# Moving the last square, the rewritten shifts, two stores and the picks of an eight-core block kernel

## The chip, the cores and the metric

The kernel runs on the 8 cores of one Trainium2 chip, with the same program on each core. The metric is the device time in microseconds of the slowest core. The program is written engine by engine: TensorE (PE), VectorE (DVE), ScalarE (ACT), GpSimd (POOL) and SyncE (SP) each have their own list of instructions, and semaphores tie the lists together.

## The reference, cut to what matters

The reference computes two blocks on a sequence of 1024 tokens with 1024 features. The first block is a layer with three mixers (mLSTM, differential attention, attention over a memory), a projection, a residual and an RMS norm. The second block is two layers; the change lies where its first layer begins:

```python
x = x + y                                  # end of the first block
x = rms_norm(x, final_g)
h = modulate(rms_norm(x, norm1_g), shift, scale)
u = h.reshape(bsz, seqlen, SSM_GROUPS, SSM_GROUP)
bu = einsum('blgh,gph->blgp', u, bbar)     # complex, 64 states per group
xs = associative_scan(...)                 # state_t = abar * state_(t-1) + bu_t
y = Re(C xs) + d * h                       # then GELU and a gated projection
```

## The kernel before, in words

Features lie on the partitions, 128 to a tile, so x is 8 tiles of 128x1024 (`x1`). All cores compute the whole sequence up to the states of the scan; behind it each core keeps only its own 128 tokens and 2 of halo (W = 130 columns, `xw`).

*Projection* (`project_out`, L1162 on). For each tile t of 8 TensorE makes two halves of 512 columns (L1323), VectorE adds them to x (L1281) and counts `added`, ScalarE squares the finished tile (L1237, `square`). Beside this ScalarE and VectorE make the "turn tables" (cosine and sine of the scan's phases) in PREP_PARTS = 8 parts: a generator gives one part per `next(side, None)`, called once per tile in ScalarE's loop. GpSimd stores each part (L1086) and counts `turns.out`. TensorE adds the squares of all tiles into the PSUM tile `two` (`total`, L1302, `add_square`); behind the loop stand add_square(6), select_x(0), add_square(7).

*Picks.* Every core runs the same program, so a core's own columns are picked by matmuls with 8 matrices, of which one is the identity and 7 are zero (`apart`, `select_x`, L1344): 8 matmuls for each tile, into `halves[0]` for tiles 0 to 2, `halves[1]` for 3 to 5, and `four` for 6 and 7. `selected` counts banks. ScalarE copies each bank to `xw` (`take_x`, L1553; x0, x1, x2). In the same way TensorE picks columns of the scan's inputs (`select_u`, L1470) and of its states (`select_states`, L1482).

*Norm and shift* (`state_space`). ScalarE computes Ln and Exp of the total (L1585, L1587, "ln" and "both"), which gives the reciprocal root for both norms. For each of 8 tiles VectorE multiplies x by gain and root (L1638, `scaled`, two buffers), and ScalarE adds the shift (L1547, `shift`) and reorders the 1024 tokens from (c, j) to (j, c), with j in 8 steps and c in 128. GpSimd stores the tile to DRAM (L1446, `h_d`), counted in `h_stored[k // 2]`. SyncE loads it back regrouped (L1406, `scan_u`): 8 loads of 128 KB for each of 4 passes, in pieces of 512 B. Pass r needs tiles 2r and 2r+1.

*Scan.* For each pass r TensorE makes inputs(r) from U and G into `four` (L1458) and select_u(r); VectorE makes products(r) with the tables (L1652 to L1660) and scans(r) (L1669), TensorE select_states(r), and VectorE back(r) (L1682, L1691), which gives the core's own states. VectorE clears their buffer z_w once (L1631), behind the wait for all turn tables. Two passes make a half: TensorE computes its output from inputs (L1492) and states (L1496); ScalarE copies it (L1570), TensorE transposes it (L1503, `turn_y`), and ScalarE takes the GELU (L1579, L1580, `AG`). The second half begins with waits for its loads (`out_landed`) and for `AG`, and with select_states(3). The tail (L2574) then does the gated projection and all later layers on the core's own columns.

What sets the order: each engine works through its list in order, so the written order of the calls is the order on the engine. SyncE's list here is tables(0); wait for all turn tables; U(0); tables(1); U(1); g(2); U(2); tables(2); U(3); g(3); tables(3); the outputs' weights; the tail's first weights. U(r) waits for `h_stored[r]`.

## Time and profile before

| | us |
|---|---|
| median of 2 runs | 1422.78 |
| the two runs | 1419.89, 1425.67 |
| profiled execution | 1420.13 |
| its span, core 7 | 1418.4 |
| spans of the eight cores | 1396.8 to 1418.4 |

The trace is that of core 7 unless a row says otherwise; times count from the start of the core's span. A row of the timeline gives start, duration, engine, line, operation, output and inputs, how many instructions are merged, and in brackets the idle time ahead of it with what ended it. SPq rows are the issuing of loads. A row of the stretches gives the stretch and its length, the busy time of PE, PEld (weight loads), DVE, ACT and POOL with their instructions, TensorE's granted clock (1.00 is full, 0.50 is half), the busy share of the DMA engines and GB/s. A row of groups gives line, engine, operation, names, sizes and count, busy time, mean ns of one, and idle time ahead.

### The profile page before, as it was taken

To read this page: it belongs to the slowest core of one execution; us is meant where nothing else is said; L and a number is where in the kernel's file an instruction comes from. 1 tells how busy PE (TensorE), PEld (TensorE's weight loads), DVE (VectorE), ACT (ScalarE), POOL (GpSimd) and SP (SyncE) were. 2 spreads that over 40 slices of the span, in tenths; PEclk is the share of its full clock that TensorE was granted. 3 is DMA by queue.
4 is the path that set the end of the run, shared out by engine and by line. 5 is a ranking of instruction groups with operands and counts; after the bars stand their busy time and mean duration, and the time that the engine had idled before them with its cause. 6 is when DMAs were issued, how large, how long until landed. Compare 5 with 4: busy or idle time off the path is not lost. (4 is left out here: it accounts for less than half of the span.)

```text
span 1418.4 us, 20382 instructions; the slowest of 8 cores (1396.8 to 1418.4 us)
## 1 busy us (share of the span) xinstructions
PE 1267.3 (89%) x8082; PEld 1072.2 (76%) x8082; DVE 771.2 (54%) x1565; ACT 511.7 (36%) x1011; POOL 82.6 (6%) x157
## 2 busy tenths in 40 slices
PE   5799989899987889999997699993788999999997
PEld 4677775777776657777766578883668999999997
DVE  3676873445686588778785466653781221152210
ACT  6532233455453234545565443327111211102111
POOL 0000000000000201111111100001000000000000
PEclk8899999999998999999999889997899999999999
DMA  7465660223556212222213485557995888888884
GB/s 226 140 179 186 206 198 15 90 74 105 189 182 227 72 60 66 79 79 64 79 49 123 119 273 168 167 182 208 181 357 187 286 288 284 290 293 282 293 285 156
DMA packets 79034, 247.77 MB, mean 175 GB/s; under 512 B 10198, under 2 KB 22358, under 8 KB 76760
## 3 DMA queue, kind: packets, MB, share of 16 engines
q1 hardware_dynamic: 68796, 215.00, 48.1%
q0 software_dynamic: 10144, 31.47, 6.9%
q8 instruction: 65, 1.06, 0.3%
q14 instruction: 29, 0.24, 0.1%
HBM read 222.83 MB, written 27.79 MB: 177 GB/s over the span
## 5 line engine op out<-in xcount | busy, mean ns | idle before, releaser
L233 PE MATMUL half<-hH,wH 128*128 128x512 f32 x576 | 241.9, 420 | 15.4 <-ACTq L585 5.0
L233 PE MATMUL half<-hH,wL 128*128 128x512 f32 x576 | 231.1, 401 | 0.0
L233 PE MATMUL half<-hL,wH 128*128 128x512 f32 x576 | 230.4, 400 | 0.0
L2574 PE MATMUL tail_acc<-tail_h,tail_ring 128*128 128x131 f32 (+1 forms) x1792 | 202.0, 274 | 0.0
L2574 PEld LDWEIGHTS tail_acc<-tail_h,tail_ring 128*128 128x128 f32 x1792 | 201.5, 190 | 0.0
L233 PEld LDWEIGHTS half<-hH,wH 128*128 128x128 f32 x576 | 112.6, 195 | 42.9 <-issue 18.7
L233 PEld LDWEIGHTS half<-hH,wL 128*128 128x128 f32 x576 | 111.4, 193 | 25.1
L233 PEld LDWEIGHTS half<-hL,wH 128*128 128x128 f32 x576 | 112.5, 195 | 22.8 <-issue 1.2
L2536 DVE TENSOR_TENSOR tail_scaled<-tail_acc,tail_rstd 128x131 f32<-128x131 f32 (+3 forms) x112 | 32.9, 294 | 126.1 <-PE tail_acc L2574 125.4
L2574 PE MATMUL tail_acc<-tail_g,tail_ring 128*128 128x128 f32 (+1 forms) x832 | 96.4, 275 | 0.0
L2574 PEld LDWEIGHTS tail_acc<-tail_g,tail_ring 128*128 128x128 f32 x832 | 94.7, 191 | 0.0
L159 DVE TENSOR_TENSOR wL<-w_stage,wH 128x1024 fp32r<-128x1024 f32 x44 | 53.7, 1223 | 51.5 <-ACT wH L154 51.0
L2196 ACT ACTIVATE diff_p<-four,diff_max 128x128 f32<-128x128 f32 (+7 forms) x64 | 46.9, 738 | 83.9 <-DVE diff_max L2255 83.9
L1323 PE MATMUL four<-out_mixH,out_wH 128*128 128x512 f32 x144 | 59.5, 413 | 8.9 <-DVE out_mixL L1152 8.9
L2612 ACT ACTIVATE tail_gate<-tail_scaled 128x130 f32<-128x130 f32 (+1 forms) x44 | 17.7, 403 | 130.8 <-DVE tail_scaled L2536 130.8
L1323 PE MATMUL four<-out_mixL,out_wH 128*128 128x512 f32 x144 | 57.4, 398 | 0.0
L1323 PE MATMUL four<-out_mixH,out_wL 128*128 128x512 f32 x144 | 57.3, 398 | 0.0
L2652 DVE SCALAR_TENSOR_TENSOR x_own<-tail_acc,mods,x_own 128x128 f32<-128x128 f32 (+1 forms) x24 | 8.4, 352 | 87.3 <-PE tail_acc L2574 87.3
L154 ACT ACTIVATE wH<-w_stage 128x1024 fp32r<-128x1024 f32 x44 | 46.4, 1056 | 23.9 <-DMA w_stage<-in_w_in 22.4
L363 DVE SCALAR_TENSOR_TENSOR y_mlstm<-y_mlstm,c_rows 128x1024 f32<-128x1024 f32 x42 | 49.5, 1219 | 0.2 <-DMA y_mlstm<-in_w_ada 0.2
L1458 PE MATMUL four<-scan_u,scan_g 128*64 128x128 f32 x256 | 20.0, 330 | 31.9 <-DMA scan_u<-s_in 25.2
L2253 DVE TENSOR_REDUCE diff_max<-four 128x1 f32<-128x128 f32 (+7 forms) x64 | 45.2, 747 | 0.0
(390 smaller groups left out, 2182.8 us busy)
## 6 DMA issues: line engine op xcount, KB each, us to landing
tail_ring<-in_w_ffn_in SPq DMA_DIRECT2D x88, 512.0 KB, 4.8
y_mlstm<-in_w_ada SPq DMA_DIRECT2D x42, 512.0 KB, 5.8
w_stage<-in_w_in SPq DMA_DIRECT2D x36, 512.0 KB, 4.2
tail_ring<-in_w_ffn_out SPq DMA_DIRECT2D x32, 512.0 KB, 5.0
y_mem<-in_w_ada SPq DMA_DIRECT2D x30, 512.0 KB, 5.1
out_w_ada<-in_w_ada SPq DMA_DIRECT2D x24, 512.0 KB, 5.6
tail_ring<-in_conv_w_in SPq DMA_DIRECT2D x24, 512.0 KB, 5.2
tail_ring<-in_ssm_w_out SPq DMA_DIRECT2D x16, 512.0 KB, 11.7
```

Of the source, the lines that this page charges most:

```text
L154: act.activation(self.wH[:, t % 2, :], self.stage[:, t % 2, :], ACT.Copy).then_inc(self.hi, 1)
L159: dve.tensor_tensor(self.wL[:, t % 2, :], self.stage[:, t % 2, :], self.wH[:, t % 2, :].bitcast(F32), ALU.subtract).then_inc(self.lo, 1)
L233: last = pe.matmul(bank(n, c0, c1), w[:, b, k * P:(k + 1) * P], s["rhs"](x, k)[:, c0:c1], start=(k == 0 and w is self.wH and x == 0), stop ...
L363: dve.scalar_tensor_tensor(out=w, in0=w, scalar=1.0, in1=cB[:, :], op0=ALU.mult, op1=ALU.mult, accum_out=mods[:, n:n + 1]).then_inc(self.s ...
L1323: last = pe.matmul(banks[n % HALVES], w[:, t % 2, k * P:(k + 1) * P], x[k][:, b * BANK:(b + 1) * BANK], start=(i == 0 and x is mixH and w ...
L1458: last = pe.matmul(accV[i][e * HALF:(e + 1) * HALF, q * P:(q + 1) * P], G[r][:, i, q * P + e * HALF:q * P + (e + 1) * HALF], U[r][:, 2 * q ...
L2196: act.activation(pr[:, i % 2, m, 0:n], sc[m][:, 0:n], ACT.Exp, scale=SCALE, bias=mx[:, m:m + 1], accum_out=rs[:, m:m + 1]).then_inc(A.sem, 1)
L2253: dve.reduce_max(mx[:, m:m + 1], sc[m][:, 0:n], AX.X).then_inc(V.sem, 1)
L2536: dve.tensor_tensor(scaled[b][:, m % 2, c0:width], sums(name)[:, c0:width], rstd[:, c0:width], ALU.mult).then_inc(sem_, 1)
L2574: last = pe.matmul(acc[t % NACC][:, s["c0"]:c1], ring[:, n % RING, j * P:(j + 1) * P], s["rhs"][:, k, s["c0"]:c1], start=(k == 0), stop=(k ...
L2612: act.activation(gate[:, i % 2, c0:W], scaled[0][:, i % 2, c0:W], ACT.Silu, bias=scaled[0][:, i % 2, W:W1]).then_inc(ffn_a[n].sem, 1)
L2652: dve.scalar_tensor_tensor(out=xw[:, m, c0:W], in0=sums(name)[:, c0:W], scalar=mods[:, g:g + 1], in1=xw[:, m, c0:W], op0=ALU.mult, op1=ALU ...
```

## The change

ScalarE's square of the last tile stands ahead of the rest of the generator and of the warm-up of Ln. TensorE picks one tile ahead of the last total and two behind it; tiles 3 to 5 follow, and tiles 6 and 7 after Ln has read the total, in the total's own bank. The first scan inputs no longer wait for x2 but for the last addition. The shifts go through the tokens in the order (j, c), so the output is written contiguously and the input is read with a step of 8 elements. SyncE stores tiles 0 and 1, GpSimd tiles 2 to 7, and SyncE's wait for all turn tables is gone. VectorE clears z_w behind the scaled tiles instead of ahead of them. select_states(3) stands behind the first half's products and ahead of turn_y(0).

```diff
--- before.py
+++ after.py
@@ -1256,10 +1256,10 @@
             if t:
                 square(t - 1)
             next(side, None)
+        square(KD - 1)
         for _ in side:
             pass
         act.activation(p.idle[:, :], eps[:, 0:1], ACT.Ln)
-        square(KD - 1)
 
     @block.vector
     def _(dve):
@@ -1326,24 +1326,27 @@
         add_square(KD - 2)
         select_x(pe, p, env, 0)
         add_square(KD - 1)
+        select_x(pe, p, env, 1, 2)
 
 
 X_BANKS = ((0, 3), (3, 6), (6, 8))
 
 
-def select_x(pe, p, env, n):
-
-    banks = (env["halves"][0][:, :], env["halves"][1][:, :], env["four"][:, 0:BANK])
-    k0, k1 = X_BANKS[n]
+def select_x(pe, p, env, *tiles):
+
+    banks = (env["halves"][0][:, :], env["halves"][1][:, :], env["two"][:, 0:BANK])
     pe.wait_ge(p.picked, CORES)
-    pe.wait_ge(p.added, 2 * KD if n == len(X_BANKS) - 1 else 2 * KD - 4 + n)
-    for k in range(k0, k1):
+    for k in tiles:
+        n, (k0, k1) = next((n, b) for n, b in enumerate(X_BANKS) if b[0] <= k < b[1])
+        if k == k0:
+            pe.wait_ge(p.added, 2 * KD if n == len(X_BANKS) - 1 else 2 * KD - 4 + n)
         for c in (*range(1, CORES), 0):
             h0 = 0 if c else HALO
             o = (k - k0) * W
             last = pe.matmul(banks[n][:, o + h0:o + W], p.apart[:, c, :], p.x1[:, k, c * OWN + h0 - HALO:(c + 1) * OWN],
                              start=(c == 1), stop=(c == 0))
-    last.then_inc(p.selected, 1)
+        if k == k1 - 1:
+            last.then_inc(p.selected, 1)
 
 
 def state_space(nc, a, env, block):
@@ -1390,6 +1393,9 @@
     B = Steps(sem("scan_back"), ["m0", "m1", "m2", "m3", "re0", "re1", "im0", "im1"])
     x_scaled = sem("scan_x_own_scaled")
 
+    def store(eng, k):
+        eng.dma_start(env["h_d"][k * P:(k + 1) * P].rearrange("p n c -> p (n c)"), shifted[k // 4][:, k % 4, :]).then_inc(h_stored[k // KT], 16)
+
     @block.sync
     def _(sp):
         def g(r):
@@ -1416,7 +1422,9 @@
         sp.wait_ge(env["modulation"].summed, env["modulation"].n)
         tables(0)
         sp.wait_ge(p.done, 2 * KD)
-        sp.wait_ge(turns.out, 16 * PREP_PARTS)
+        for k in range(KT):
+            sp.wait_ge(*NA.after(f"shift{k}"))
+            store(sp, k)
         inputs(0)
         tables(1)
         inputs(1)
@@ -1441,14 +1449,16 @@
 
     @block.gpsimd
     def _(pool):
-        for k in range(KD):
+        for k in range(KT, KD):
             pool.wait_ge(*NA.after(f"shift{k}"))
-            pool.dma_start(env["h_d"][k * P:(k + 1) * P].rearrange("p n c -> p (n c)"), shifted[k // 4][:, k % 4, :]).then_inc(h_stored[k // KT], 16)
+            store(pool, k)
 
     @block.tensor
     def _(pe):
         def inputs(r):
             pe.wait_ge(in_landed[r], ALL_IN)
+            if not r:
+                pe.wait_ge(p.added, 2 * KD)
             if r:
 
                 pe.wait_ge(*V.after("p3", r - 1))
@@ -1503,10 +1513,11 @@
                     last = pe.transpose(accY[b][:, j % 4 * P:(j % 4 + 1) * P], Y[:, j, :, :].rearrange("p i h -> p (i h)"), ident[:, :])
                 last.then_inc(TY, 1)
 
-        select_x(pe, p, env, 1)
-        select_x(pe, p, env, 2)
+        select_x(pe, p, env, 3, 4, 5)
+        pe.wait_ge(*NA.after("ln"))
+        select_x(pe, p, env, 6, 7)
+        inputs(0)
         pe.wait_ge(*NA.after("x2"))
-        inputs(0)
         select_u(0)
         pe.wait_ge(*NA.after("square"))
         for k in range(KD):
@@ -1529,7 +1540,6 @@
             if half:
 
                 pe.wait_ge(AG, 3)
-                select_states(3)
             pe.wait_ge(*B.after("im1", 2 * half + 1))
             for i in range(KD):
                 for s in range(SLOTS):
@@ -1538,13 +1548,15 @@
                     for s in range(SLOTS):
                         last = from_states(half, s, i, part)
             last.then_inc(TY, 1)
+            if not half:
+                select_states(3)
             turn_y(half)
 
     @block.scalar
     def _(act):
         def shift(k):
             act.wait_ge(*NV.after(f"scaled{k}"))
-            act.activation(by_step(shifted[k // 4][:, k % 4, :]), xs[:, k % 2, :].rearrange("p (c j) -> p c j", j=STEP), ACT.Identity,
+            act.activation(shifted[k // 4][:, k % 4, :].rearrange("p (j c) -> p j c", j=STEP), xs[:, k % 2, :].rearrange("p (c j) -> p j c", j=STEP), ACT.Identity,
                            bias=mods[:, k:k + 1]).then_inc(NA.sem, 1)
 
         def take_x(n, bank):
@@ -1593,7 +1605,7 @@
         take_x(1, accY[1])
         shift(6)
         shift(7)
-        take_x(2, env["four"])
+        take_x(2, total)
         act.wait_ge(*NA.after("x2"))
         act.activation(sq_w[:, :, :], xw[:, :, :], ACT.Square).then_inc(NA.sem, 1)
         decays(0)
@@ -1627,8 +1639,6 @@
         dve.wait_ge(*NV.after("gain0"))
         dve.tensor_tensor(gg[:, :], gain[:, 0:KD], col[:, f0:f0 + KD], ALU.mult).then_inc(NV.sem, 1)
         dve.memset(eps2[:, :], EPS * EPS).then_inc(NV.sem, 1)
-        dve.wait_ge(turns.out, 16 * PREP_PARTS)
-        dve.memset(z_w[:, :, :, :, :, :], 0.0).then_inc(zeroed, 1)
         dve.wait_ge(*NA.after("both"))
         dve.wait_ge(*NV.after("gains"))
         for k in range(KD):
@@ -1640,6 +1650,8 @@
         for b in range(2):
             dve.wait_ge(*NA.after(f"x{b}"))
             dve.memset(accY[b][:, :], 0.0).then_inc(zeroed, 1)
+        dve.wait_ge(turns.out, 16 * PREP_PARTS)
+        dve.memset(z_w[:, :, :, :, :, :], 0.0).then_inc(zeroed, 1)
 
         def products(r):
             cs, sn = (tab[r][:, :, i, 0:TAB_ALL] for i in range(2))
```

## Rows read from the trace of the kernel before

**Rows 1.** The cores: span and mean granted clock.

```profile
core 7: 1418.4 us, clock 0.955
```

**Rows 2.** The chain that ended last, where it begins: start, us, what.

```profile
1080.82 7.40 PE tail_acc L2574 x64
```

**Rows 3.** Stretches of 5 us, core 7.

```profile
970.00:975.00 5.00, 0.67 (x6) 0.47 (x5) 3.85 (x3) 5.00 (x3) 1.17 (x3) 0.79 0.26 105
975.00:980.00 5.00, 0.00 (x0) 0.00 (x0) 2.93 (x3) 5.00 (x6) 1.58 (x4) 0.50 0.95 277
...
1020.00:1025.00 5.00, 0.00 (x0) 0.00 (x0) 4.70 (x12) 0.00 (x0) 0.00 (x0) 0.91 1.18 150
```

**Rows 4.** Timeline of ACT, from the last square to x2.

```profile
957.13 1.28 ACT L1261 ACT_TABLE_LOAD   x1
...
958.53 1.13 ACT L1237 ACTIVATE out_square<-x,out_weight 128x1024 f32<-128x1024 f32 x1
961.79 1.11 ACT L1585 ACTIVATE norm_both<-two,norm_eps 128x1024 f32<-128x1024 f32 x1 [2.12 <-issue]
...
964.22 1.06 ACT L1587 ACTIVATE norm_both<-norm_both 128x1024 f32<-128x1024 f32 x1
967.85 7.65 ACT L1547 ACTIVATE norm_shifted_a<-norm_scaled,mods 128x1024 f32<-128x1024 f32 x4 [2.58 <-DVE norm_scaled L1638]
...
983.44 0.42 ACT L1553 ACTIVATE x_own<-four 128x260 f32<-128x260 f32 x1
```

**Rows 5.** Timeline of PE, picks and the last total.

```profile
953.18 5.54 PE L1344 MATMUL half<-x,pick_apart 128*128 128x130 f32 x48
959.72 1.98 PE L1302 MATMUL two<-out_square,ones 128*128 128x512 f32 x4 [1.00 <-ACT out_square L1237]
...
966.91 3.75 PE L1344 MATMUL four<-x,pick_apart 128*128 128x130 f32 x32
```

**Rows 6.** Timeline of DVE, clearing z_w and the first scaled tiles.

```profile
965.77 0.96 DVE L1631 MEMSET scan_states_apart<- 128x1088 f32 x1 [8.12 <-DMA prepared_tables<-turns_tables]
966.65 2.35 DVE L1638 SCALAR_TENSOR_TENSOR norm_scaled<-x,norm_gains,norm_both 128x1024 f32<-128x1024 f32 x2
```

**Rows 7.** Timeline of PE in the scan: what ended its waits.

```profile
994.84 6.31 PE L1458 MATMUL four<-scan_u,scan_g 128*64 128x128 f32 x64 [24.18 <-DMA scan_u<-s_in]
...
1025.75 6.22 PE L1458 MATMUL four<-scan_u,scan_g 128*64 128x128 f32 x64 [6.78 <-DMA scan_tables<-prepared_tables]
...
1063.81 6.16 PE L1482 MATMUL two<-scan_states,pick_apart 128*128 128x272 f32 x16 [3.88 <-DVE scan_states L1669]
```

**Rows 8.** Groups by form: the shifts, and two reductions of VectorE.

```profile
L2253 DVE TENSOR_REDUCE diff_max<-four 128x1 f32<-128x128 f32 x8 | 1.9, 280 | 0.0
L916 DVE TENSOR_REDUCE prep_same_feature<-ident 128x16 f32<-128x128 f32 x1 | 0.4, 373 | 0.0
...
L1547 ACT ACTIVATE norm_shifted_a<-norm_scaled,mods 128x1024 f32<-128x1024 f32 x4 | 7.6, 2058 | 2.6 <-DVE norm_scaled L1638 2.6
```

**Rows 9.** Timeline of POOL, the first stores of h.

```profile
970.26 0.53 POOL L1446 DMA_DIRECT2D s_in<-norm_shifted_a  x1 [12.32 <-ACT norm_shifted_a L1547]
974.36 1.06 POOL L1446 DMA_DIRECT2D s_in<-norm_shifted_a  x2 [3.57 <-ACT norm_shifted_a L1547]
```

**Rows 10.** Timeline of SP, the first two U loads.

```profile
977.49 5.22 SPq L1406 DMA_DIRECT2D scan_u<-s_in  x8
...
983.46 15.19 SPq L1406 DMA_DIRECT2D scan_u<-s_in  x8
```

**Rows 11.** POOL's stores of h, L1446: from issue to landing.

```profile
DMA to landing us min/median/max: 2.9/7.0/10.8
```

**Rows 12.** Timeline of ACT and DVE around the last pick.

```profile
1060.25 0.17 ACT L1580 ACTIVATE s_y_own<-half 128x8 f32<-128x8 f32 x1
...
1070.95 1.27 DVE L1691 TENSOR_TENSOR scan_states_apart<-scan_products 64x136 f32<-64x136 f32 x4
```

**Rows 13.** Timeline of PE of core 1, the last pick.

```profile
1054.24 5.98 PE L1482 MATMUL two<-scan_states,pick_apart 128*128 128x272 f32 x16 [5.22 <-DMA scan_ca<-prepared_ca]
```

## The prediction

> **What bounds the kernel now.** I read the cores first: the profiled execution takes 1420.13 us, core 7 has the longest span, 1418.4 us [rows 1]. The 1.7 us around it I leave alone. The page's chain that ended last goes back without a gap to 1080.8 us of core 7 and is matmuls of the tail; the change doesn't touch the tail, so what counts is when the tail's first matmul can start, 1080.82 us [rows 2].
>
> Next, the stretches of 5 us. From 975 us on the 16 DMA engines are busy all the time (0.95 and more), and at the end of that load with few bytes to show for it, 150 GB/s, because the scan's inputs come back from DRAM in pieces of 512 B. But between 970 and 975 us they are busy for 0.26 of the time [rows 3]. So the stage is a queue of transfers that starts late. What sets its start is a chain: last square, total of the squares, Ln and Exp for 1/rms, scaled tile, shifted tile, store, and reload as U.
>
> **The change part by part.** (1) *Last square first.* "Ahead of the turn tables" is not what happens. The loop calls the tables' generator eight times and there are eight parts, so nothing is left when the moved square comes; ACT has issued part 8 already. The square only passes ACT's warm-up, a table load of 1.28 us and an operation of one column: it can start at 957.13 instead of 958.53 [rows 4], 1.40 us earlier. TensorE waits for it: the last total's matmuls start at 959.72, just when the square is done, and Ln starts when they end [rows 5, 4]. Table load and warm-up take 1.5 us and now lie beside the 1.98 us of these matmuls, so Ln and Exp come 1.40 us earlier, and Exp ends at 963.88 instead of 965.28 [rows 4].
>
> (2) *The zeroing of z_w behind the scaled tiles.* VectorE waited until 965.77 for the last stored turn table and then cleared for 0.96 us; the first scaled tile began at 966.65 [rows 6]. It now begins right behind Exp, at 963.9: parts 1 and 2 together give 2.75 us. The memset moves to about 982 us, ahead of products that don't start before 990; that hides it. If this cover were gone it would cost 0.96 us.
>
> (3) *Picks.* The count of matmuls is the same. TensorE now picks one tile (of three, 5.54 us) before the last total, so it stops near 955.0 and waits 3.2 us instead of 1.0 [rows 5]. The other seven tiles take 7 x 1.85 = 12.9 us and end near 973.2 instead of 970.7 [rows 5]. ACT copies tiles 3 to 5 only behind shift 5, so nothing waits for that. Tiles 6 and 7 go into the total's bank, free after Ln; the first products lose their wait for x2, worth nothing: x2 is there at 983.9 [rows 4] and their data at 994.84 [rows 7]. What the longer stop may cost is the clock. In the stretch 970 to 975 the granted clock is 0.79, which is 2.1 us at half (1.2 GHz instead of 2.4), so it fell 2.2 us after the matmuls ended; in 1020 to 1025 it is 0.91 [rows 3], a fall at 1024.1, 5.1 us after TensorE stopped [rows 7]. Bounds for part 3 are 0 and 2.0 us (the total's four matmuls at half clock); I take 0.
>
> (4) *Shifts.* Eight operations of 128x1024. Before, they read in order and write with a step of 512 B: 2.05 us each [rows 8], 1.9 from start to start [rows 4]. Both sides in order cost 1.06 us (Exp, the same engine and size [rows 4]). The new form writes in order and reads with a step of 32 B, which no row of ACT shows in SBUF. The nearest is one of VectorE: a reduction of 128 elements read with a step of 64 B takes 373 ns, one in order 280 ns [rows 8], or 0.73 ns more per element; over 1024 elements that is 0.75 us, and 1.06 + 0.75 = 1.8 us. So the ends are 1.06 and 2.05 us, and I take the old 1.9: the price changes sides. The two shifts of pass 0 then end at 963.9 + 1.2 + 3.8 = 968.9.
>
> That row is also what the Trainium skill says in "SBUF — State Buffer", section "Door 1: The DMA port swizzle": accesses in one 16-byte line run at full bandwidth and each new line costs. A step of 32 B takes a new line each time, for a read as for a write, so by this rule alone the rewritten shift saves nothing and the sum is the one below; were only writes to pay, it would be rival A's.
>
> (5) *SP stores pass 0's h.* Before, shift 1 ended near 971.7, but POOL issued its store only at 974.36, together with that of shift 2, 4.1 us after its first [rows 9]. U's loads began at 977.49 [rows 10], so 5.85 us behind the shift. SP is idle there and should issue within 0.1 us. The landing: POOL's fastest was 2.9 us, and 977.49 - 974.36 = 3.1 us bounds the late one; the slowest took 10.8 [rows 11], under full load. With the DMA engines almost idle I take 3.1, the nearer row; POOL's median, 7.0, is the other end. Gain 5.85 - 0.1 - 3.1 = 2.65 us, with ends 2.85 and a loss of 1.25. U's loads begin at 977.49 - 2.75 - 2.65 = 972.1. SP's wait for the last turn table goes too (landed 965.77, no cost). On SP, the reloads, tables(1) and all later loads stand behind the two stores; they needed them landed anyhow.
>
> A rule against this part: the Trainium skill, "DMA: Bandwidth & Descriptors", "Issuing engines are not separate DMA queues", says that another issuing engine saves only its own time to initiate, usually small. By that rule part 5 would give near nothing and the sum would be 2.75. The trace disagrees at this one place: shift 1 lay finished for 2.6 us before its store was issued.
>
> (6) *From U to the end.* U took 977.49 to 994.84 to land [rows 10, 7], beside the six other stores and tables(1). The same bytes follow the same start, so it lands 5.4 us earlier, and with the transfer queue full all through, so do the later ones: tables(2) held the third products by 6.78 us [rows 7]. Everything behind moves by 5.4 us.
>
> (7) *Last states picked behind the first half's products.* On core 7 this pick waited for the scans, 3.88 us [rows 7], not for what stood ahead of it: the first half's GELUs were over at 1060.42, and the pick began at 1063.81. They now come after the pick: transposes and GELUs need 1.8 us, while VectorE needs 2.25 us after the pick for the states that the second half wants too (the pick ends at 1069.97, they are there at 1072.22) [rows 12]. They are hidden by 0.5 us; gain 0. On core 1 the pick waited for a load that only the second half needs, 5.22 us [rows 13]; there it starts 1.3 us earlier, but core 1 isn't last.
>
> **Sum:** 1.40 + 1.35 + 2.65 = 5.4 us, 1420.13 - 5.4 = 1414.7 us for an execution like the profiled one. That one lies 2.65 us under the median of the runs shown, 1422.78; I forecast the median: 1422.78 - 5.4 = 1417.4 us.
>
> **Rivals.**
> A, *reads with a step are free.* For: the penalty seen on ACT is on its writes, and the VectorE row has 16 results instead of one. Against: that same row. Shift at 1.06 us: VectorE's 1.2 us per tile then sets the pace and pass 0 is shifted at 963.9 + 2.35 + 1.06 = 967.3, 1.6 us more: gain 7.0, 1415.8 us.
> B, *given back.* Pass 1's store waits for POOL's second issue: if POOL again pauses 4.1 us behind its first store (now shift 2, near 970.9), store 3 is issued at 975.0, when its shift used to end (967.85 + 7.65 = 975.5 [rows 4]), so U of pass 1 starts little before its old 983.46 [rows 10], and tables(2), issued behind it on SP, land little before their old time. With the median landing, 7.0 [rows 11], that is 982.0 us, so the gain is 1.5 us: 1421.3 us. For: the pause is in the rows. Against: the transfer engines don't run dry meanwhile. Until U's landing they have to move 4.2 MB of stores, 1.05 of U and 1.19 of tables(1), 6.4 MB; at the 277 GB/s of the stretch from 975 [rows 3] some 4 MB of it is done by 982.
> C, *slower than before.* The same pause, with store 3 landing as late as the slowest did, 10.8 us [rows 11], because U of pass 0 now competes with it: 975.0 + 10.8 = 985.8, and SP sits in front of U of pass 1 until then, 2.3 us later than 983.46. Tables(2) and all behind come 2.3 us late: 1425.1 us. It decides as soon as store 3 lands after 983.4. Against: it has lasted under 7.7 us so far.
> D, *the clock falls in TensorE's 3.2 us stop.* 2.0 us off the gain: 1419.4 us. It falls in the forecast's own range.
>
> **Numbers.** Forecast (with D) 0.50, A 0.27, B 0.16, C 0.07. The landing (a loss of 1.25 to a gain of 2.85), the clock (2.0) and the medians' own scatter (1419.89 to 1425.67 in two runs, so 2.9 to a side) give the range: 1410.5 to 1424.0 us. 2% is 28 us, about what a measurement of this kernel can tell from no change; all the stage's stalls together are about that and none of the cases comes near. Faster by over 2%: 0.01; within: 0.98; slower: 0.01.
>
> **What would show it.** Right: ACT's last square right behind the turn tables, Ln near 960.4 if the core starts the stage at the same time; 8.2 us from Exp's end to U's first load instead of 12.2; U landing in 17 us; the shifts still about 1.9 us apart; the last pick still waiting for the scans. Shifts at 1.1 us would show A. Equal distance from the first U load to the tail's first matmul as before, 103.3 us, would show part 6; 107 us would show B. Wrong would be: U's loads later than 9 us behind Exp, or the gain in a stage that the change doesn't touch.

## The result and the profile after

| | before | after |
|---|---|---|
| median of all runs, us | 1418.23 (24 runs) | 1411.41 (25 runs) |
| ratio | | 0.9954, 95% interval 0.9942 to 0.9965 |
| profiled execution, us | 1420.13 | 1411.82 |
| its longest span, us | 1418.4 (core 7) | 1410.0 (core 0) |

The change makes the kernel 0.46% faster, which is 6.5 us of 1418 (5.0 to 8.2 us). The forecast was 5.4 us. The first two runs of the kernel before had a median of 1422.78, and the forecast stood on it; over 24 runs the kernel before is 4.5 us lower, so the forecast of 1417.4 us is 6 us over the measured median, though its difference is near. Some executions are slow, with the cores of a die at a lower granted clock; the ratios leave them out, and two of the profiles below, "pick late" (1434.55 us) and "no reorder" (1438.94 us), are of such executions, whose clock was lost mostly outside the stage looked at here.

Line numbers have moved: the shifts are L1559 (L1547 before), Ln and Exp L1597 and L1599, the stores L1397, U's loads L1412, the first products L1468, the state picks L1492. The first view is the timeline of ScalarE on core 0, the slowest core; it answers to [rows 4].

```profile
957.66 0.69 ACT L1079 ACTIVATE turns_tables<-turns_tables 128x580 f32<-128x580 f32 x1
958.25 1.13 ACT L1237 ACTIVATE out_square<-x,out_weight 128x1024 f32<-128x1024 f32 x1
959.40 1.28 ACT L1262 ACT_TABLE_LOAD   x1
960.70 0.20 ACT L1262 ACTIVATE out_idle<-eps 128x1 f32<-128x1 f32 x1
962.19 1.11 ACT L1597 ACTIVATE norm_both<-two,norm_eps 128x1024 f32<-128x1024 f32 x1 [1.29 <-issue]
...
964.61 1.06 ACT L1599 ACTIVATE norm_both<-norm_both 128x1024 f32<-128x1024 f32 x1
967.02 8.41 ACT L1559 ACTIVATE norm_shifted_a<-norm_scaled,mods 128x1024 f32<-128x1024 f32 x4 [1.35 <-DVE norm_scaled L1648]
```

The square does stand behind all turn tables, and the table load now lies beside TensorE's total. The first shift starts 1.35 us behind the end of Exp, 2.57 before. But four shifts take 8.41 us instead of 7.65.

The second view is TensorE's timeline of the same core ([rows 5]) and its granted clock by the microsecond (busy time, clock, DMA share, GB/s).

```profile
954.42 1.95 PE L1346 MATMUL half<-x,pick_apart 128*128 128x130 f32 x16
959.44 2.67 PE L1302 MATMUL two<-out_square,ones 128*128 128x512 f32 x4 [3.06 <-ACT out_square L1237]
```

```profile
959.00:960.00 1.00, 0.56 (x2) 1.00 1.05 158
960.00:961.00 1.00, 1.00 (x3) 0.80 1.10 316
961.00:962.00 1.00, 1.00 (x3) 0.50 0.79 241
```

TensorE stops for 3.06 us (1.00 before), the clock falls at 960.6 in the middle of the total, and its four matmuls take 2.67 us instead of 1.98: rival D, on this core.

The third view is SP's stores and its loads of U for passes 0 and 1, then POOL's first two stores ([rows 9, 10]).

```profile
969.28 2.34 SPq L1397 DMA_DIRECT2D s_in<-norm_shifted_a  x2
975.50 3.93 SPq L1412 DMA_DIRECT2D scan_u<-s_in  x8
...
985.85 8.76 SPq L1412 DMA_DIRECT2D scan_u<-s_in  x8
```

```profile
973.65 0.53 POOL L1397 DMA_DIRECT2D s_in<-norm_shifted_a  x1 [14.48 <-ACT norm_shifted_a L1559]
977.98 0.53 POOL L1397 DMA_DIRECT2D s_in<-norm_shifted_a  x1 [3.79 <-ACT norm_shifted_b L1559]
```

SP issues each store within 0.1 us of the end of its shift, the second at 971.30. From there it takes 4.20 us until U's first load. POOL pauses again, 4.33 us between its first two stores, now those of tiles 2 and 3: the first comes out 0.3 us behind its shift, the second 2.5 us. U of pass 1 needs that second store. It is issued at 985.85, 32.3 us behind the end of the last addition; in the kernel before it was issued 31.1 us behind it on core 7 (983.46).

The fourth view is TensorE in the scan ([rows 7]), the fifth the chain that ended last, where the tail begins ([rows 2]). On this core the third products now wait 2.30 us for VectorE and not for tables(2). On the other seven cores they still wait for tables(2), 0.4 to 4.5 us; before, six of eight waited for it, 3.2 to 7.3 us.

```profile
991.76 5.15 PE L1468 MATMUL four<-scan_u,scan_g 128*64 128x128 f32 x64 [16.12 <-DMA scan_u<-s_in]
...
1031.23 5.38 PE L1468 MATMUL four<-scan_u,scan_g 128*64 128x128 f32 x64 [2.30 <-DVE scan_t L1670]
1055.42 5.92 PE L1492 MATMUL two<-scan_states,pick_apart 128*128 128x272 f32 x16 [5.97 <-DVE scan_states L1681]
```

```profile
1072.54 7.40 PE tail_acc L2586 x64
```

Cores reach this stage at different times (15 us apart in the profile before, 17 after), so I compare a distance, from the end of VectorE's last addition to x (L1281) to the tail's first matmul, in four pieces and as the mean over the eight cores of a profile. Each number in the table below is worked out from the timelines of all cores. The mean of the last column has a standard error of about 1 us (the cores lie 114.6 to 123.1 us in the changed kernel), so a difference of two such means is uncertain by about 1.5 us; the first two pieces repeat better, to about 0.5 us.

| kernel | addition to Exp's end | Exp to first U load | U load to landing | landing to tail | addition to tail |
|---|---|---|---|---|---|
| before | 12.92 | 11.92 | 16.01 | 83.30 | 124.15 |
| after | 11.75 | 9.39 | 13.58 | 83.46 | 118.18 |
| after, once more | 11.92 | 9.91 | 15.02 | 82.86 | 119.71 |
| stepped writes | 11.75 | 10.16 | 15.14 | 82.17 | 119.22 |
| stores on POOL | 12.01 | 11.52 | 13.58 | 81.84 | 118.95 |
| three tiles ahead | 11.66 | 8.32 | 12.74 | 84.71 | 117.42 |
| pick late | 11.74 | 9.58 | 13.34 | 85.60 | 120.26 |
| clear first | 11.72 | 10.70 | 12.89 | 83.23 | 118.54 |
| square last | 14.43 | 10.64 | 14.41 | 82.43 | 121.91 |
| no reorder | 11.89 | 8.56 | 17.27 | 81.82 | 119.54 |
| U alone | 11.68 | 9.41 | 13.29 | 85.20 | 119.58 |
| three tiles, stepped writes | 11.66 | 8.46 | 14.45 | 83.36 | 117.93 |
| two tiles ahead | 11.40 | 8.40 | 12.23 | 85.77 | 117.80 |
| three tiles, SP stores four | 11.66 | 8.68 | 11.26 | 85.90 | 117.50 |

The stage is 6.0 us shorter in the first profile after and 4.4 us in the second, in line with the measured 5.0 to 8.2 given the 1.5 us of error: the gain lies in this stage, and ahead of the landing (from the last addition to the landing 40.85 us before, 34.7 and 36.9 after; from there to the tail 83.3 before, 83.5 and 82.9 after).

### The profile page after: what moved, and what is told of

The parts are those of the page before. It is cut to its first block and busy times, and to the rows that moved or that the text cites. A ratio compares the mean times of both kernels' runs of the same rounds, so it can differ in the third digit from the quotient of the medians.

```text
span 1410.0 us, 20383 instructions; the slowest of 8 cores (1393.5 to 1410.0 us)
## 1 busy us (share of the span) xinstructions
PE 1268.1 (90%) x8082; PEld 1074.2 (76%) x8082; DVE 771.3 (55%) x1565; ACT 512.9 (36%) x1011; POOL 81.6 (6%) x155
## 5 line engine op out<-in xcount | busy, mean ns | idle before, releaser
L2548 DVE TENSOR_TENSOR tail_scaled<-tail_acc,tail_rstd 128x131 f32<-128x131 f32 (+3 forms) x112 | 32.9, 294 | 126.1 <-PE tail_acc L2586 125.4
L2326 PE MATMUL four<-diff_k,diff_q 64*128 64x512 f32 (+3 forms) x192 | 39.6, 517 | 3.2 <-ACT diff_p L2208 1.7
```

The lines of the kernel that those rows point to most:

```text
L2326: last = pe.matmul(sc[m][:, c0:c1], qh[rows, h % 2, j * P:n], kh[rows, h % 2, c0:c1], start=True, stop=True)
L2548: dve.tensor_tensor(scaled[b][:, m % 2, c0:width], sums(name)[:, c0:width], rstd[:, c0:width], ALU.mult).then_inc(sem_, 1)
```

## The experiments

The whole kernel's times say little of the parts. With 10 to 13 runs each, the ratios to the kernel before are 0.9935 (interval 0.9894 to 0.9975, stepped writes), 0.9977 (0.9931 to 1.0022, stores on POOL), 0.9939 (0.9892 to 0.9985, three tiles), 0.9954 (0.9914 to 0.9993, pick late), 0.9993 (0.9943 to 1.0044, clear first), 0.9910 (0.9838 to 0.9982, U alone), 0.9953 (0.9920 to 0.9986, three tiles with stepped writes), 0.9937 (0.9912 to 0.9963, two tiles), 0.9968 (0.9927 to 1.0008, SP stores four) and 0.9939 (0.9909 to 0.9970, the changed kernel once more). The kernel with the square last ran once and the one without the reordering four times, so they have no ratio. The runs are from three chips, on which the kernel before had medians of 1428.6, 1434.4 and 1421.1 us. The intervals overlap, so no single part's worth shows in the whole time, and I read the pieces of the table.

### Stepped writes

```diff
-            act.activation(shifted[...].rearrange("p (j c) -> p j c", j=STEP), xs[...].rearrange("p (c j) -> p j c", j=STEP), ACT.Identity,
+            act.activation(by_step(shifted[...]), xs[...].rearrange("p (c j) -> p c j", j=STEP), ACT.Identity,
```

> The changed kernel with the old form of the shifts (read in order, write with a step of 512 B). In the changed kernel the shifts are 2.10 us apart, before 1.91. Theory 1 (the form only sets the pace of the shifts): 1.91 us apart again, the first U load comes 0.4 us earlier behind Exp (9.0 us instead of 9.4, mean of the cores), and the kernel is 0 to 0.5 us faster than the changed one (ratio to before 0.995). Theory 2 (slower shifts help, since the six later stores then compete less with U's loads): the time from U's first load to its landing grows from 13.6 us towards 14.5, and the kernel is no faster or up to 0.5 us slower. Rival (stepped writes and not stepped reads are dear once SP's stores run beside them): shifts over 2.1 us.

The shifts are back at 1.9 us apart, so the new form costs 0.2 us a tile and saves nothing. Theory 1 missed at the load, though: U's first load comes at 10.16 us and not at 9.0, since SP's second store took 3.5 to 6.1 us to land (mean 4.78, against 3.75 in the changed kernel). Whether theory 2 holds can't be told: U's landing takes 15.14 us, more than the 14.5 it asked for, but the changed kernel's own repeat took 15.02.

The data of SP's second store had mostly moved after 2.5 us in both of the cores below; what differs is the end. The transfers from the issue of the second store to U's first load, core 1 (6.1 us) and core 3 (3.7 us), in 40 equal slices (busy tenths), and by queue (packets, MB, share):

```profile
DMA  9200079999998520010007999999979581100010
...
q0 software_dynamic: 141, 0.52, 30.8%
q1 hardware_dynamic: 180, 0.61, 25.9%
q8 instruction: 1, 0.02, 1.1%
```

```profile
DMA  7943000248969598995969411011010110195969
...
q1 hardware_dynamic: 188, 0.64, 43.8%
q0 software_dynamic: 44, 0.18, 12.1%
```

On core 1 a packet that loads instructions falls into the store's time, and so does POOL's next store. Over all 96 core profiles with SP stores, 35 have such a packet there and wait 4.65 us on average, 61 have none and wait 3.21. (A longer wait has more room for a packet, so this alone doesn't prove the cause.)

The traces show where the packet lies. Each core has just one at this place, of 16 KB, and it moves with TensorE's order. Counted from the last addition it starts at 12.3 to 15.5 us with two or three tiles picked ahead of the last total, and at 15.7 to 19.3 us in the two profiles of the changed kernel, late on the cores that lost their clock. The changed kernel issues its second store at 17.0 to 18.8 us.

### Stores on POOL

```diff
-        for k in range(KT):
-            sp.wait_ge(*NA.after(f"shift{k}"))
-            store(sp, k)
...
-        for k in range(KT, KD):
+        for k in range(KD):
```

> The changed kernel with all eight stores of h on GpSimd again. Theory 1 (SP's stores are what brings U forward): GpSimd pauses some 4 us behind its first store again, U's first load comes 11 us behind Exp instead of 9.4, from there U lands in 16 us instead of 13.6, because the later stores get nearer to it; together some 3 to 4 us of the gain of 6.5 are lost, ratio 0.9975. Rival (the gain is all of the earlier scaled tiles): Exp to U's first load stays under 10 us and the ratio stays at 0.995.

POOL pauses 4.3 us on every core, and U's first load comes at 11.52 us, 2.1 (or 1.6, by the second profile) later than in the changed kernel. So SP's stores are worth 1.6 to 2.1 us there. But the stage's end is 118.95, within the 118.2 and 119.7 of the changed kernel: theory 1 missed the landing (13.58, not 16), and the tail starts only 95.4 us behind the first load (97.0). What a store on SP gains for pass 0 is paid for at pass 1: with POOL's pause back between tiles 0 and 1, U of pass 1 is issued 29.7 us behind the last addition as a mean, and 32.3 us (32.0 in the repeat) in the changed kernel. The second products start 49.5 us behind it, between the 48.3 and 50.3 of the changed kernel.

### Three tiles ahead

```diff
-        select_x(pe, p, env, 0)
+        select_x(pe, p, env, 0, 1, 2)
         add_square(KD - 1)
-        select_x(pe, p, env, 1, 2)
```

> The changed kernel with three tiles picked ahead of the last total instead of one, so TensorE stops for some 0 to 1 us instead of 3.1 ahead of it. Theory 1 (the stop lets the clock fall on some cores: last addition to end of Exp takes 11.4 us on four cores and 11.9 to 12.4 on the others): 11.4 to 11.5 us on all eight cores, clock 1.0 during the last total, mean 0.35 us better; ratio 0.995 or 0.0002 under it. Rival (the picks themselves run into the square and delay the last total): 11.6 us or more on all cores, since three tiles end at the time at which the square ends.

Core 0 of it, TensorE's total at full clock:

```profile
946.59 1.88 PE L1302 MATMUL two<-out_square,ones 128*128 128x512 f32 x4
```

Last addition to Exp's end is 11.65 or 11.66 on all eight cores, against 11.40 to 12.38 in the changed kernel. Each theory had one half: no core loses its clock, as theory 1 said, but the third tile costs 0.26 us on all, as the rival said. What nobody expected is that the second store lands in 2.63 to 2.88 us on all eight cores, with no instruction packet in any of these windows, and the first U load comes 8.32 us behind Exp instead of 9.39. Only TensorE's order differs, and with it the place of the instruction packet, which here starts at 12.3 to 15.4 us behind the last addition, before the second store's issue at 17.3.

### The last pick late

```diff
             if half:
                 pe.wait_ge(AG, 3)
+                select_states(3)
...
-            if not half:
-                select_states(3)
             turn_y(half)
```

> The changed kernel with the last states picked at the start of the second half again. Theory 1 (the pick waits for the scans wherever it stands): no change on cores where it waited for VectorE; from U's landing to the tail's first matmul 83.5 us as in the changed kernel; ratio 0.995. Rival (it waits for the second half's loads, as on cores 1 to 3 before): with U 5 us earlier and the loads bound by the transfer engines, several cores wait for scan_ca and lose 1 to 2 us there; ratio 0.996.

The rival was right for some cores. Core 0 of it:

```profile
1044.46 5.68 PE L1492 MATMUL two<-scan_states,pick_apart 128*128 128x272 f32 x16 [5.17 <-DMA scan_ca<-prepared_ca]
```

The wait for `scan_ca` is 4.62 to 5.76 us on cores 0 to 3, against 3.87 us on cores 4 to 7, where the pick waits for the scans. In the changed kernel the pick waits for VectorE on every core, 5.97 us with TensorE's transposes now behind it, and starts 0.05 us behind the last scan. With the pick late it starts 1.0 to 2.1 us behind it on cores 0 to 3 and 0.26 us on the others. So part 7 brings the pick forward by 1 to 2 us on such cores and by 0.2 us on the others. Whether that reaches the tail isn't shown. From U's landing to the tail takes 85.60 us (83.46 and 82.86 with the pick early), but about 1 us of this difference lies ahead of the last scan's end, where the pick plays no part, and the versions with two and with three tiles ahead have 85.8 and 84.7 us with the pick early.

### Clear first

```diff
+        dve.wait_ge(turns.out, 16 * PREP_PARTS)
+        dve.memset(z_w[...], 0.0).then_inc(zeroed, 1)
         dve.wait_ge(*NA.after("both"))
```

> The changed kernel with z_w cleared ahead of the scaled tiles again, behind the wait for all turn tables. Theory 1 (part 2 as predicted): the first shift starts 2.2 to 3.8 us behind Exp as in the kernel before instead of 1.35, so U's first load comes 1.0 to 2.3 us later behind Exp (about 11 us instead of 9.4); the kernel is 1 to 2 us slower than the changed one. Rival (U's landing then shortens, since it is bound by the stores that are issued in the meantime): from the last addition to U's landing 38.7 us, the same as in the changed kernel's mean of 34.7 plus less than 1.

The first shift starts 2.9 to 4.1 us behind Exp (mean 3.52, against 1.35), 2.2 us later, but U's first load only 1.3 us later, because SP's store then lands in 2.89 us on average. The instruction packet keeps its place here (15.6 to 17.5 us behind the last addition) while the second store comes later, at 19.0 to 20.6 us, so the packet doesn't fall into its time. This is a second way of keeping the two apart, beside TensorE's order, and the landing is short in both. From the last addition to U's landing it is 35.3 us against 34.7 and 36.9 of the changed kernel: as the rival said, the landing is not later by more than 1 us (its own figure of 38.7 us was off), and part 2 alone buys nothing that these profiles can show at the end (118.5). The ratio, 0.9993, points to theory 1, but its interval holds 0.995 too, so it stays open what part 2 is worth in the whole time.

### Square last

```diff
-        square(KD - 1)
         for _ in side:
             pass
         act.activation(p.idle[:, :], eps[:, 0:1], ACT.Ln)
+        square(KD - 1)
```

> The changed kernel with the last square behind the warm-up of Ln again. TensorE has one tile picked ahead of it, so it stops for 4.5 us instead of 3.1. Theory 1: the square starts 1.4 us later and the clock falls on more of the cores in the longer stop, so from the last addition to the end of Exp 12.9 us at full clock and 13.5 to 14.5 where it falls, against 11.4 and 12.1 in the changed kernel. Rival (Ln's table load was what held it): 12.0 us or less.

```profile
947.92 3.63 PE L1302 MATMUL two<-out_square,ones 128*128 128x512 f32 x4 [4.58 <-ACT out_square L1237]
```

TensorE stops for 4.58 us, the clock is at half for most or all of the total (3.63 us instead of 1.98; 3.2 to 3.8 on the eight cores), and the piece takes 14.1 to 14.7 us on all cores, not 12.9 on any. So moving the square is worth 2.5 to 2.7 us in the new order of picks. With the square last the stop is 1.5 us longer; the rest is the clock's.

### No reorder

```diff
-            act.activation(shifted[...].rearrange("p (j c) -> p j c", j=STEP), xs[...].rearrange("p (c j) -> p j c", j=STEP), ACT.Identity,
+            act.activation(shifted[...], xs[...], ACT.Identity,
```

> The changed kernel with the shifts reading and writing in order; it leaves out the reordering of the tokens from (c, j) to (j, c), so the scan gets them in another order. This measures the step's price. Theory 1: 1.06 us an operation, some 1.2 to 1.3 us apart (VectorE's scaled tiles then set the pace); pass 0 is shifted 1.7 us earlier than in the changed kernel, U's first load comes 7.7 us behind Exp, but the six later stores all come earlier too, so U's landing takes longer (15 us instead of 13.6), and of 1.7 us little is left at the end. Rival A of the prediction (a faster shift is worth its whole difference): landing stays at 13.6 and the kernel is 1.7 us faster than the changed one.

This kernel leaves out the reordering, so it doesn't compute the reference; it only prices the step.

The group of the shifts in this kernel (ns: least, median, most), and in the changed one:

```profile
L1559 ACT ACTIVATE norm_shifted_a<-norm_scaled,mods x4: 1148/1149/1151, 990.2 to 993.9; 128x1024 f32<-128x1024 f32 x4
```

```profile
L1559 ACT ACTIVATE norm_shifted_a<-norm_scaled,mods x4: 2171/2181/2182, 967.0 to 973.2; 128x1024 f32<-128x1024 f32 x4
```

In order a tile takes 1.15 us; read with a step of 32 B it takes 2.18; written with a step of 512 B 2.06 [rows 8]. So a step costs 1.0 us on the read and 0.9 us on the write. The Trainium skill's rule of 16-byte lines ("SBUF — State Buffer", "Door 1: The DMA port swizzle"), by which each access to a new line pays, leads one to expect a price on either side, and these rows agree. Theory 1 missed the first load, which comes 8.56 us behind Exp and not 7.7 because SP's second store lands in 4.84 us. What it said of the landing holds and more: all eight stores come early, U's landing takes 17.27 us, and the tail starts at 119.5. A shift at half its price buys nothing here that this one profile can show.

### U alone

```diff
         for k in range(KT, KD):
+            if k == 2 * KT:
+                pool.wait_ge(in_landed[0], ALL_IN)
             pool.wait_ge(*NA.after(f"shift{k}"))
```

> The changed kernel with GpSimd's stores of tiles 4 to 7 held until pass 0's inputs have landed. Theory 2 (U's landing is bound by the stores that compete with it): U lands in 8 to 10 us instead of 13.6, so the first products come 4 to 5 us earlier; but the later passes' loads have the same bytes to wait for, so from U's landing to the tail's first matmul grows by 3 to 5 us, and the kernel is between 1 us faster and 3 us slower than the changed one. Rival (U's landing is bound by its own 512 B pieces): 12 us or more, and the kernel is 3 us slower or worse, because the held stores come late.

```profile
984.70 5.23 PE L1470 MATMUL four<-scan_u,scan_g 128*64 128x128 f32 x64 [12.54 <-DMA scan_u<-s_in]
```

U lands in 13.29 us (13.58), so theory 2 fell: the stores of tiles 4 to 7 aren't what holds it. The rival's 12 us or more holds, but not its slower kernel (ratio 0.9910, stage 119.58). What is left beside U's own pieces of 512 B are the stores of tiles 2 and 3 and tables(1); no run takes them apart. Over the 112 core profiles of all kernels the landing goes with the MB that POOL's queue moved meanwhile, 10.2 us + 2.2 us per MB (correlation 0.80); with 0.90 MB here that line gives 12.2. (A longer landing leaves time for more MB, so this is no proof of a cause either.)

### Three tiles, stepped writes; two tiles; SP stores four; the changed kernel again

The first combines the two edits above. The other two, against the changed kernel with one tile and with three tiles ahead:

```diff
-        select_x(pe, p, env, 0)
+        select_x(pe, p, env, 0, 1)
         add_square(KD - 1)
-        select_x(pe, p, env, 1, 2)
+        select_x(pe, p, env, 2)
```

```diff
         inputs(0)
+        for k in range(KT, 2 * KT):
+            sp.wait_ge(*NA.after(f"shift{k}"))
+            store(sp, k)
         tables(1)
```

> The changed kernel with three tiles picked ahead of the last total and the old form of the shifts. Theory (the three-tile order moves an instruction load of TensorE out of the landing of SP's second store, 2.65 us instead of 3.2 to 6.1): Exp to U's first load 7.9 us (8.3 less 2 x 0.2), last addition to Exp's end 11.66; the shifts' faster pace then costs U's landing about 1 us (13.7 instead of 12.7), so the stage is within 1 us of the three-tile version: last addition to the tail's first matmul 117 to 118. Rival (the stepped writes themselves slow SP's store, which took 3.5 to 6.1 us beside them): Exp to U's first load over 9 us.

> The changed kernel with two tiles picked ahead of the last total and one behind. TensorE then stops for 1.3 us. Theory 1 (only the stop's length decides on the clock, and three tiles ended 0.26 us behind the square): 11.40 us from the last addition to Exp's end on all eight cores; and since TensorE is behind the three-tile order by one tile less than the changed kernel, SP's second store lands in 2.7 to 3.5 us, mean 3.0; Exp to U's first load 8.6. Rival (the clock may fall in any stop at this place): some cores over 11.8.

> Three tiles ahead of the last total, and SP stores pass 1's two tiles as well, behind U's first loads; GpSimd only tiles 4 to 7. Theory (rival B of the prediction has a grain: GpSimd's pause of 4.3 us behind its first store holds pass 1's tile back): the pause now falls between tiles 4 and 5, U of pass 1 is issued within 6 us of U of pass 0 instead of 10, but both compete from the start, so U of pass 0 lands 1 to 2 us later; the stage's end within 1 us of the three-tile version. Rival (the second pass's loads gain all of it): U's landing to the tail's first matmul 2 us shorter, kernel 2 us faster than with three tiles alone.

> The changed kernel once more, on the same chip as the three runs beside it, to see how far the stage's times repeat: last addition to Exp's end 11.4 to 12.4 us with two or more cores over 11.8, Exp to U's first load 9.4 +- 0.5, U's landing 13.6 +- 1, from there to the tail 83.5 +- 1.5 (means over the cores). If the last addition to Exp is 11.4 on all cores, the fall of the clock was chance and not the order's.

With three tiles and stepped writes U's load comes at 8.46 us, not at 7.9: the second store lands in 3.09 us on average, so neither theory is met, and the stage ends at 117.9. With two tiles the piece up to Exp is 11.40 or 11.41 us on all eight cores, the store lands in 2.64 to 3.13 us, and U's load comes at 8.40, 0.2 us sooner than theory 1 said, which is near in the rest. Core 0 of it:

```profile
942.92 1.98 PE L1302 MATMUL two<-out_square,ones 128*128 128x512 f32 x4 [1.27 <-ACT out_square L1237]
```

With SP storing four tiles, U of pass 0 lands in 11.26 us, 1 to 2 us earlier and not later, and the second pass's loads are not issued sooner (core 1: 978.56, 16.7 us behind 961.85), since SP's own list puts two more stores ahead of them. That expectation missed on both counts. The rival, which gave the second pass all the gain, missed too: landing to tail takes 85.9 us. The changed kernel once more has 11.40 to 13.19 us up to Exp, more than the 12.4 expected, with five cores over 11.8. So the fall of the clock comes with the order: over the eight profiles with a stop of 3.07 us it fell on 29 of 64 cores (2 to 5 in a profile), and in the five with a stop of 1.3 us or less on none of 40. What decides on the core isn't shown. An instruction packet falls into the store's landing on seven of its cores (four in the first profile), and U lands in 15.02 us, outside the 12.6 to 14.6 that were expected.

The version with two tiles ahead is better up to the landing: it takes 32.0 us, against 34.7 and 36.9. But its second products start 48.4 us behind the last addition, and those of the changed kernel 48.3 and 50.3, so most of the lead is gone by pass 1. At the end 117.8 against 118.2 and 119.7 is within the error, and its time (1412.68 us, ratio 0.9937) is not to be told from the changed kernel's beside it (1411.60, 0.9939). No run shows a kernel that is faster than the changed one.

## Why the prediction was right, and where its steps were not

The total was right: 5.4 us were forecast, 6.5 (5.0 to 8.2) measured, and the stage moved by 4.4 to 6.0. The chain of waits was read rightly, but that the number came so near is in part luck. Up to U's first load the stage gained 3.7 us (3.0 in the repeat) and not 5.4, and 2.4 (1.0) us that the forecast had no term for came in at U's landing. The forecast's own sign of being wrong, U's loads later than 9 us behind Exp, is met: 9.39 and 9.91 us as means, over 9 on seven of eight cores both times. U's landing was to take 17 us and took 13.6 and 15.0 as means (16.0 before). The range, too, is not what its three terms add up to: from 1417.4 us the landing, the clock and the scatter give 1414.3 to 1426.2 us, and the measured 1411.4 lies below that, inside the stated range alone.

*Part 1, right.* The reading that the square passes only the warm-up held. 1.40 us were expected. Cores that kept their clock gained 1.52; with the clock's loss taken in, the means are 1.17 and 1.00.

*Part 3, where D came in.* I took 0 for the clock and 2.0 as the bound. It costs 0.4 to 1.8 us on four cores and then on five of eight. The order with two tiles shows that this loss was not needed.

*Part 2, right at its place, too large by the mean.* The first shift starts 1.2 us sooner behind Exp on core 7 (2.58 to 1.35), which is the term of 1.35, but only 0.88 us sooner as a mean (2.23 to 1.35). Clearing first again moves it by 2.2 us, yet the landing of U hardly moves.

*Part 4, right.* I chose the slow end for a stepped read by the one VectorE row; rival A is out. That row was weak ground: of the two reductions compared, one reads SBUF and gives 16 results, the other reads PSUM and gives one, so the step isn't all that differs. Measured is even a little more than the old price, 2.08 us from start to start instead of 1.87. So pass 0 is shifted 5.6 us behind Exp and not 5.0.

*Part 5, the landing was too cheap.* From the second shift's end to U's load it took 5.72 us before and 3.77 after (means; 4.30 in the repeat), a gain of 1.95 (1.42) instead of 2.65. The term that was off is the landing of SP's second store: 3.1 us by my row, 3.75 and 4.27 measured. Only the orders with two or three tiles ahead and the one that clears first have 2.7 to 3.1 us, and in none of them does an instruction load fall into it. The Trainium skill's rule that the issuing engine saves only its own time ("DMA: Bandwidth & Descriptors", "Issuing engines are not separate DMA queues") is nearer to the end of the stage (118.95 with POOL's stores) than to its start.

*Part 6, U's landing taken as fixed.* I had the distance from the first U load to the tail unchanged. It shrank from 99.3 to 97.0 and 97.9 us, as a mean. All of this lies in U's landing (16.01 us before, 13.58 and 15.02 after); from the landing to the tail nothing came in (83.30; 83.46 and 82.86). "Everything behind moves by 5.4 us" did not hold at pass 1. Behind the last addition, as means over the cores, the products of the four passes start at 40.9, 52.9, 68.5 and 82.0 us before, and at 34.7, 48.3, 62.9 and 75.8 after: 6.1, 4.6, 5.6 and 6.1 us sooner (4.0, 2.7, 3.9 and 4.3 in the repeat).

*Part 7, put at nothing for the slowest core.* It brings the pick forward by 1 to 2 us on cores where the second half's loads come late, but no gain behind the landing shows in the changed kernel's profiles.

*Rivals B and C.* Their mechanism was there, and my "against" didn't answer it. POOL's pause moved to tile 3, and U of pass 1, which needs this tile, is issued 32.3 us (32.0) behind the last addition as a mean, 1.0 (0.7) us later than before, though U of pass 0 is issued 3.7 (3.0) us earlier. Seven of eight cores (four in the repeat) now wait 0.8 to 4.8 us for it at their second products, and before it was two. What both rivals had wrong is what follows: the later loads caught up, and tables(2) was issued 3.4 (2.5) us earlier than before. This is also where the versions with two and three tiles lose their lead: their U of pass 1 is issued at 32.9 and 34.0 us.

What stays open is what makes the landing of SP's second store long. Two edits that keep the instruction packet out of its time shorten it, but no run moved such a load by itself, and single cores without a packet took up to 5.7 us.

## What to carry to other kernels

In these ScalarE operations a step in the access pattern cost as much on the read (2.18 us a tile) as on the write (2.06), so swapping the sides of a reordering bought nothing. When a stage is a chain of waits at its start and a full transfer queue behind, measure how much of an earlier start is still there at the stage's end, and follow the second transfer as well as the first: here pass 0's inputs landed 6 us sooner (4 in the repeat), but the loads for pass 1 were issued later than before. And when work is taken from ahead of a wait to fill a later gap, leave enough of it to keep TensorE's stop short.

## What the runs showed that I had not expected

- A stop of 3.1 us ahead of four matmuls cost TensorE its full clock on two to five of eight cores, and one of 4.6 us on all; stops of 1.3, 1.0 and about 0 us on none. In the same program and at the same place some cores kept it.
- The landing of a 512 KB store on SP took from 2.63 to 6.42 us. In the two cores looked at closely the data had mostly moved in the first 2.5 us, and what is long is the end, in which the transfer engines are nearly idle but for POOL's next store.
- POOL's second store came 4.1 to 4.3 us behind its first in every kernel with an ordinary pace of shifts, whichever tiles they stored, and 3.5 us with the fast shifts.
